# AdaLN matvecs in column groups, bias added in the spreading matmul, and a new order of the weight blocks

### What does this kernel compute?

```python
def adaln_params(cvec, w_ada, b_ada):
    mod = jax.nn.silu(cvec) @ w_ada + b_ada
    return split_cols(mod, (D_MODEL, D_MODEL, D_MODEL))
...
    shift, scale, gate = adaln_params(c, w_ada, b_ada)
    shift_c, scale_c, gate_c = adaln_params(c_ctx, w_ada, b_ada)
    hx = rms_norm(x, norm_w) * (1 + scale[:, None]) + shift[:, None]
    hc = rms_norm(ctx, norm_w) * (1 + scale_c) + shift_c
    px = hx @ w_in
    # then retention and grouped-query attention on px and the context's part,
    # gated, projected by w_o_ret and w_o_att, merged, projected by w_out
    x_new = x + gate[:, None] * out
```

### Which lines change?

The four blocks are loaded in the order ADA_ORDER = (2, 0, 3, 1), where index 0 and 1 are the halves of shift and 2 and 3 those of scale,, and the own tile's tokens are loaded behind the first block. Of the eight products of a block, product k goes to partitions 32*(k mod 4) and up of the output, that is to one of four groups of 32 columns of the array; the vectors are padded with zeros to 32 columns for that (vec_wide). VectorE copies these four partial sums out of PSUM as they are (take_sums). The spreading matmul then sums the four groups, with a pick of 128 rows, behind a second matmul that puts the bias into the same bank. norm_w is spread by two matmuls of its own (norm_bc), and (1 + scale) * norm_w is formed on 128 partitions. The first half of the own tile is shifted, scaled and transposed before the matvecs of the third and fourth block, the second half behind them.

```diff
@@ -112,6 +112,10 @@
 MASK_SLOTS = XT - 1 + 2 * CT
 
 
+ADA_SPLIT = 4
+ADA_ORDER = (2, 0, 3, 1)
+
+
 def core_constants(core):
 
     order = [core] + [t for t in range(XT) if t != core]
...
@@ -130,8 +134,9 @@
     rows4 += [(1, 0, 1, P * core + CTX - P * t) for t in range(CT)]
     rows4 += [(0, 1, -1, SEQ - P * core + P * t) for t in range(CT)]
     slots = np.repeat(np.array(rows4, np.float32).T[None], P, axis=0)
-    pick = np.zeros((2, 2, P), np.float32)
-    pick[0, 0], pick[1, 1] = 1, 1
+    pick = np.zeros((P, 2, P), np.float32)
+    for v in range(2):
+        pick[v::P // ADA_SPLIT, v] = 1
     return order, {"rope_in": rope, "dist_in": dist, "slots_in": np.ascontiguousarray(slots),
                    "ident_in": np.eye(P, dtype=np.float32), "pick_in": pick}
 
...
@@ -222,9 +227,13 @@
             ring.append(pair(m, "ring1", [P, KT, P]))
             xh = [sb(m, f"xh{i}", [P, D]) for i in range(2)]
             mod_rows = sb(m, "mod_rows", [P, 4, D])
+            with ExitStack() as a:
+                norm_bc = sb(a, "norm_bc", [P, D])
             kvst = [sb(m, f"kvst{i}", [P, 2 * ATT_KV_W]) for i in range(2)]
             kn = sb(m, "kn", [P, ATT_KV_W])
             rope_k = sb(m, "rope_k", [P, 4, AKV, AD // 2])
+            with ExitStack() as a:
+                vec_wide = sb(a, "vec_wide", [P, KT, P // ADA_SPLIT])
             rqT = pair(m, "rqT", [P, 2 * RH, P])
             junk = sb(m, "junk", [P, D], BF16)
             with ExitStack() as a:
...
@@ -387,6 +397,15 @@
         RG_SIDES = sum(name == "rg" for name, _ in SIDE)
         BC_BANKS = (2, 3, 4, 5, 6, 7, 2, 3)
         BC_ROWS = ((0, 0), (1, 0), (0, 1), (1, 1), (3, 0), (3, 1), (2, 0), (2, 1))
+        SHIFT_NO = {1: 1, 3: 2, 4: 3, 5: 4}
+        SCALE_NO = {0: 1, 2: 2, 6: 3, 7: 4}
+
+        def row_taken(eng, m):
+
+            if m in SHIFT_NO:
+                eng.wait_ge(shift_out, SHIFT_NO[m])
+            else:
+                eng.wait_ge(scale_out, SCALE_NO[m])
 
         def side_bank(e):
             return e % 4
...
@@ -437,7 +456,7 @@
             def load_ada(n):
                 for i in range(2):
                     at = slice(4 * i, 4 * i + 4)
-                    sp.dma_start(ada_block(n)[:, at, :], ada[n][:, at, :]).then_inc(ada_in[2 * n + i], 16)
+                    sp.dma_start(ada_block(n)[:, at, :], ada[ADA_ORDER[n]][:, at, :]).then_inc(ada_in[2 * n + i], 16)
 
             def load_w(n):
                 if SLOT[n] >= 5 and PREV[n] is None:
...
@@ -472,8 +491,8 @@
                 sp.dma_start(kv_rows[t], kvst[t % 2][:]).then_inc(kv_spilled[t % 2], 16)
 
             load_ada(0)
+            load_x(0)
             load_ada(1)
-            load_x(0)
             load_ada(2)
             load_ada(3)
             load_w(0)
...
@@ -579,6 +598,7 @@
                 pool.tensor_tensor(o[:, :, :, 0], rope_k[:, 0], rope_k[:, 1], ALU.subtract)
                 pool.tensor_tensor(o[:, :, :, 1], rope_k[:, 2], rope_k[:, 3], ALU.add).then_inc(k_ready, 1)
 
+            pool.memset(vec_wide[:], 0.0).then_inc(wide_zero, 1)
             for n in range(2):
                 lo_w(n)
             shift(1)
...
@@ -633,12 +653,15 @@
                               ret_log2_decay[0].rearrange("a h -> (a h)").partition_broadcast(P)),
                              (slot_tab[:], slots_in), (dist[:], dist_in)):
                 act.dma_start(dst, src).then_inc(small_in, 16)
-            act.wait_ge(vec_in_s, 16)
-            act.activation(vec_cols[:], vec_cols[:], ACT.Silu).then_inc(vec_ready, 1)
             for dst, src in ((norm_rows[:], norm_w[0].partition_broadcast(2)),
                              (b_rows[:], b_ada[0, 0:2 * D].partition_broadcast(2)),
                              (pick[:], pick_in), (ident[:], ident_in)):
                 act.dma_start(dst, src).then_inc(rows_in, 16)
+            act.wait_ge(vec_in_s, 16)
+            act.activation(vec_cols[:], vec_cols[:], ACT.Silu).then_inc(vec_ready, 1)
+            act.wait_ge(vec_ready, 1)
+            act.wait_ge(wide_zero, 1)
+            act.copy(vec_wide[:, :, 0:2], vec_cols[:].rearrange("p (v k) -> p k v", k=KT)).then_inc(wide_ready, 1)
             for dst, src in ((rope_own[:], rope_in[0]),
                              (qk_norm[:, 0, :], q_norm_w[0].partition_broadcast(P)),
                              (qk_norm[:, 1, :], k_norm_w[0].partition_broadcast(P))):
...
@@ -684,20 +707,22 @@
 
                 act.wait_ge(h_turned, t + 1)
                 if t == 1:
-                    act.wait_ge(rows_sum, 4)
+                    act.wait_ge(bc_done, 6)
                 if t == 2:
                     act.wait_ge(qn_turned, RH)
                 if t >= 3:
                     act.wait_ge(sc_done, t - 1)
                 act.copy(flat(hT(t)[0][:]), span(2 * (t % 2), 2)).then_inc(ht_hi, 1)
 
-            def rows_from_psum(m):
+            def shift_row(m):
                 act.wait_ge(bc_done, m + 1)
                 row, half = BC_ROWS[m]
-                act.copy(mod_rows[:, row, half * W:(half + 1) * W], ps[:, BC_BANKS[m], :]).then_inc(bc_out, 1)
+                act.copy(mod_rows[:, row, half * W:(half + 1) * W], ps[:, BC_BANKS[m], :]).then_inc(shift_out, 1)
 
             def kv_tile(t):
                 act.wait_ge(kv_done, t + 1)
+                if t == 0:
+                    act.wait_ge(scale_out, 4)
                 if t >= 2:
                     act.wait_ge(kv_spilled[t % 2], 16 * (t // 2))
                 src = ps[:, 4 + t % 2, :]
...
@@ -715,10 +740,13 @@
                 act.activation(stat_k[:, 1, t, :], stat_k[:, 1, t, :], ACT.Sqrt).then_inc(k_rms, 1)
 
             squares(0)
+            for half in range(2):
+                act.wait_ge(norm_done, half + 1)
+                act.copy(norm_bc[:, half * W:(half + 1) * W], ps[:, half, :]).then_inc(norm_out, 1)
+            root(0)
             for t in range(1, XT - 1):
                 mask_slot(mask_of(t), t - 1)
             hi_w(0)
-            root(0)
             hi_w(1)
 
             def high_own(half):
...
@@ -726,21 +754,17 @@
                 act.copy(flat(own[0][:, 4 * half:4 * half + 4, :]), ps[:, half, :]).then_inc(own_hi if half == 0 else ht_hi, 1)
 
             high_own(0)
-            for m in range(2):
-                rows_from_psum(m)
+            shift_row(1)
             high_own(1)
-            for m in range(2, 4):
-                rows_from_psum(m)
+            shift_row(3)
             hi_w(2)
             hi_w(3)
-            rows_from_psum(4)
-            rows_from_psum(5)
+            shift_row(4)
+            shift_row(5)
             hi_w(N_KV)
             squares(1)
             root(1)
             mask_slot(mask_of(XT - 1), XT - 2)
-            rows_from_psum(6)
-            rows_from_psum(7)
 
             def query(ch):
                 wait_used(act, 2 * ch + 1)
...
@@ -1026,20 +1050,36 @@
                 dve.wait_ge(ht_hi, t + 1)
                 dve.tensor_tensor(flat(hT(t)[1][:]), span(2 * (t % 2), 2), flat(hT(t)[0][:]).bitcast(F32), ALU.subtract).then_inc(ht_lo, 1)
 
-            def add_row(n):
-
-                if n == 0:
-                    dve.wait_ge(rows_in, 64)
+            def take_sums(n):
+
                 dve.wait_ge(ada_used, n + 1)
-                at = slice(n * W, (n + 1) * W)
-                if n < 2:
-                    ins = dve.tensor_tensor(ada_rows[:, at], ps[0:2, n % 2, :], b_rows[:, at], ALU.add)
-                else:
-                    step.then(dve.tensor_tensor(ada_rows[:, at], ps[0:2, n % 2, :], b_rows[:, at], ALU.add))
-                    ins = dve.scalar_tensor_tensor(out=ada_rows[:, at], in0=ada_rows[:, at], scalar=1.0,
-                                                   in1=norm_rows[:, (n - 2) * W:(n - 1) * W], op0=ALU.add, op1=ALU.mult)
-                ins.then_inc(rows_sum, 1)
-
+                dve.tensor_copy(ada_sums[:, n * W:(n + 1) * W], ps[:, 6 + n % 2, :]).then_inc(rows_sum, 1)
+
+            def scale_row(m):
+
+                row, half = BC_ROWS[m]
+                at = slice(half * W, (half + 1) * W)
+                dve.wait_ge(bc_done, m + 1)
+                dve.wait_ge(norm_out, half + 1)
+                dve.scalar_tensor_tensor(out=mod_rows[:, row, at], in0=ps[:, BC_BANKS[m], :], scalar=1.0, in1=norm_bc[:, at],
+                                         op0=ALU.add, op1=ALU.mult).then_inc(scale_out, 1)
+                dve.wait_ge(scale_out, SCALE_NO[m])
+
+
+            def own_half(half):
+                v = xh[0][:, half * W:(half + 1) * W]
+                scaled, ready = ((own_scaled, own_ready), (x_scaled, h0_ready))[half]
+                dve.wait_ge(bc_done, 2 * half + 1)
+                dve.scalar_tensor_tensor(out=v, in0=ps[:, BC_BANKS[2 * half], :], scalar=1.0, in1=v,
+                                         op0=ALU.add, op1=ALU.mult).then_inc(scaled, 1)
+                dve.wait_ge(bc_done, 2 * half + 2)
+                dve.wait_ge(scaled, 1)
```

(108 more changed lines are left out.)

### What does the profiler show before the change?

One profiled execution on the slowest core, in us unless ns is written; L12 is line 12 of the kernel. 1 busy time (PEld: TensorE's weight loads), 2 busy tenths in 40 slices (PEclk: granted clock), 3 DMA queues, 4 the chain that ended last, 5 costly groups with the idle time before them and its releaser, 6 DMA issues.

```text
span 499.9 us, 5105 instructions; the slowest of 8 cores (487.4 to 499.9 us)
## 1 busy us (share of the span) xinstructions
PE 447.1 (89%) x1972; PEld 343.1 (69%) x1972; DVE 268.1 (54%) x267; ACT 278.2 (56%) x380; POOL 201.2 (40%) x110
## 2 busy tenths in 40 slices
PE   2977996989999999999488989999999999997796
PEld 0112575777888888887366868888888887875575
DVE  0245555443346342248976466449984254577953
ACT  2894875643434242347487966549836554576530
POOL 0006110033655473003705745608867683305604
PEclk9998599899999999999879989899999999999879
DMA  7999279542532411579815434446565556899701
GB/s 203 300 313 344 79 236 312 204 152 83 167 123 73 151 63 64 176 255 318 300 43 213 168 110 190 185 153 224 204 189 196 154 247 252 298 335 364 307 0 43
DMA packets 22644, 97.39 MB, mean 195 GB/s; under 512 B 2646, under 2 KB 6616, under 8 KB 13658
## 3 DMA queue, kind: packets, MB, share of 16 engines
q1 hardware_dynamic: 21600, 96.42, 55.7%
q10 hardware_dynamic: 1020, 0.64, 0.5%
HBM read 88.67 MB, written 8.39 MB: 194 GB/s over the span
## 4 chain that ended last, share of the span: by engine, by line
PE 55%; DMA 15%; DVE 9%; issue 9%; ACT 6%; POOL 3%; POOLq 1%; SPq 1%; ACTq 0%
PE ps L1341 36%; PE ps L1609 11%; DMA w_raw<-stream_dram 10%; DMA ada<-ada_dram 5%; DVE w_lo L982 4%; PE ps L1353 3%; PE ps L1384 3%; ACT w_hi L630 3%; PE ps L1375 2%; POOL w_lo L556 2%; DVE soft L1178 1%; DVE sT_lo L1197 1%; ACT soft L852 1%; POOLq L141 1%; POOL xh L562 1%
## 5 line engine op out<-in xcount | busy, mean ns | idle before, releaser
L556 POOL TENSOR_TENSOR w_lo<-w_raw,w_hi 128x2048 fp32r<-128x2048 f32 x22 | 105.5, 4798 | 137.0 <-ACT w_hi L630 137.0
L630 ACT CAST w_hi<-w_raw 128x2048 fp32r<-128x2048 f32 x62 | 117.9, 1911 | 42.1 <-DMA w_raw<-stream_dram 42.0
L982 DVE TENSOR_TENSOR w_lo<-w_raw,w_hi 128x2048 fp32r<-128x2048 f32 x40 | 115.3, 2897 | 33.0 <-ACT w_hi L630 33.0
L1341 PE MATMUL ps<-w_hi,own_hi 128*128 128x512 f32 x120 | 49.6, 413 | 2.6 <-DVE w_lo L982 2.5
L1341 PE MATMUL ps<-w_lo,own_hi 128*128 128x512 f32 x120 | 48.2, 402 | 0.0
L1341 PE MATMUL ps<-w_hi,own_lo 128*128 128x512 f32 x120 | 48.2, 402 | 0.0
L617 POOL TENSOR_TENSOR hn_lo<-hn_raw,hn_hi 128x512 fp32r<-128x512 f32 x20 | 31.1, 1572 | 26.7 <-ACT hn_hi L911 26.7
L562 POOL TENSOR_TENSOR xh<-xh,mod_rows 128x1024 f32<-128x1024 f32 x9 | 21.5, 2390 | 48.2 <-DVE xh L1022 33.4
L1384 PE MATMUL ps<-ada,vec_cols 128*2 128x512 f32 x64 | 29.7, 624 | 12.5 <-DMA ada<-ada_dram 12.5
L1609 PE MATMUL ps<-p_hi,hn_hi 128*128 128x512 f32 x80 | 31.1, 389 | 0.0
L1609 PE MATMUL ps<-p_lo,hn_hi 128*128 128x512 f32 x80 | 31.1, 389 | 0.0
(11 more groups left out here) (217 smaller groups left out, 968.9 us busy)
## 6 DMA issues: line engine op xcount, KB each, us to landing
w_raw<-stream_dram SPq DMA_DIRECT2D x62, 1024.0 KB, 7.1
ada<-ada_dram SPq DMA_DIRECT2D x8, 1024.0 KB, 21.1
xh<-tokens_dram SPq DMA_DIRECT2D x10, 512.0 KB, 4.2
h_rows<-xh SPq DMA_DIRECT2D x10, 512.0 KB, 2.7
hn_raw<-h_rows SPq DMA_DIRECT2D x20, 256.0 KB, 2.9
kv_rows<-kvst SPq DMA_DIRECT2D x10, 256.0 KB, 2.1
k_raw<-kv_rows SPq DMA_DIRECT2D x1, 1280.0 KB, 6.6
v_raw<-kv_rows SPq DMA_DIRECT2D x1, 1280.0 KB, 10.1
```

The lines of the kernel that those rows point to most:

```text
L556: pool.tensor_tensor(w[SLOT[n]][1][:], w_raw(n), w[SLOT[n]][0][:].bitcast(F32), ALU.subtract).then_inc(w_lo_pool, 1)
L630: act.copy(w[SLOT[n]][0][:], w_raw(n)).then_inc(w_hi, 1)
L982: dve.tensor_tensor(w[SLOT[n]][1][:], w_raw(n), w[SLOT[n]][0][:].bitcast(F32), ALU.subtract).then_inc(w_lo_dve, 1)
L1341: ins = pe.matmul(out, stat[a], mov[b], start=start and k == 0 and i == 0, stop=stop and k == len(terms) - 1 and i == 2)
```

### How fast was the old version?

| what | value |
|---|---|
| runs of the kernel | 504.54, 501.53, 504.42 us (median 504.42) |
| span of the profiled execution, slowest core | 499.9 us (its own time is not listed apart; the cores span 487.4 to 499.9) |
| PE busy | 447.1 us, 89% of the span |
| DVE, ACT, POOL busy | 268.1, 278.2, 201.2 us |
| chain that ended last, by engine | PE 55%, DMA 15%, DVE 9%, issue 9%, ACT 6% |
| matvecs of AdaLN (line 1384) | 64 records, 29.7 us busy |
| bytes moved | 97.39 MB, mean 195 GB/s |

### What was expected?

The head was taken as bound by AdaLN weight transfers, then small steps to the first projection. Doubled spreading (1.8, 3.7, 1.9 us) made the fourth projection 5.2 us late, discounted to about 3.5: 507.5 us, range 499 to 512.5.

### What happened to the run time?

Change in run time: +1.6%.

The changed kernel takes 510.33 us (median of 4 runs, 509.23 to 511.57) against 503.17 us for the kernel before (501.53 to 504.54, 4 runs: the three of the table of before and one more). The ratio is 1.0157, with a 95% interval of 1.0108 to 1.0207: 8 us slower. Every ratio in this document is one of undisturbed runs against undisturbed runs of the kernel before on the same chip; where such a ratio is turned into a time, it is multiplied by 503.17 us.

What follows compares the result with a forecast made beforehand.

Steps and rivals of the forecast that it cites:

- That the matvecs' own time is not on the path: Kernel head: matvecs end near 38 us and the 4.57 us multiply goes, yet PE idles about 8 us before spreading.
- That the sums wait behind ScalarE: Kernel head: DVE takes sums 2 and 3 only behind own_lo, which waits for ScalarE; spreading begins near 46.6 us.
- That the clock halves: Spreading in the head: PE's idle of about 8 us halves its clock to 0.50; 3.4 us had been enough.
- The sum up to the first projection: Head: bias matmuls add about 1.8 us, then 3.7 before the first projection, which starts near 60.3 instead of 56.9.
- Behind the first projection: Between projections: doubled spreading adds 1.9 us; the fourth projection ends near 77.4 instead of 72.2, 5.2 us late.
- The discount for slack behind it: Behind the projections: slack was to absorb part of the 5.2 us delay, leaving about 3.5 us slower in all.
- The clock that might recover sooner: Spreading in the head: full-height matmuls might restore the clock sooner; shares the discount from 5.2 to about 3.5 us.
- The stated way to the other side: Head: these matmuls keep the clock up, projections run fast from 53.5 us, kernel ends near 500 us; no own chance given.
- within 1%: Whole kernel: time within 1% of the kernel before, chance 0.5; slower by over 1% had 0.35, faster 0.15.

### Why was the prediction right, and where its steps missed?

The main cause of the 8 us: the change adds eight bias matmuls of two rows to the chain of spreading matmuls in front of the projections, and there they do two things. They double the number of matmuls, and they keep TensorE's clock at half rate, so that each takes about 2.0 us instead of 1.05. With them left out the kernel took 0.9944 of the time before (the changed kernel 1.0157). With them kept in number and place but widened with zeros to 128 rows it took 0.9984. So of the 2.1% between with and without, 1.7% is what the two-row form costs; the other 0.4% lies within the intervals. Of the 8.0 us by which the fourth projection ended earlier with the widened form, about 6 are the clock and about 2 are that a two-row and a 128-row matmul in turn start 1.05 us apart and two of 128 rows 0.86; this split is my estimate from the steps between matmuls at either clock.

- **That the matvecs' own time is not on the path.** Right. The forecast was that the time saved there would turn into idle time. With the groups the last two matvecs took 6.0 us, with one column group 13.9 us, and the kernel took 1.0157 and 1.0126 of the time before. The time at which they end was missed: 42.4 us instead of 38, since they start only at 36.40 us, behind the transposes of the own tile's first half, and began at half clock (0.60 over these 6.0 us).
- **That the sums wait behind ScalarE.** Right. VectorE copies the third and fourth block's sums only behind own_lo, which waits for ScalarE's w_hi of the second streamed piece. The third sum was forecast to be spread from 46.6 us and was from 47.09. With the copies put ahead of own_lo the kernel took 1.0049 of the time before, 1.1% less than the changed kernel. That w_hi began between 41.7 and 46.8 us on the eight cores; on the core where it began last, the third sum was spread only from 50.59 us.
- **That the clock halves.** Right in the number (0.50 in the trace), incomplete in the reason. I put it to the idle time of PE alone. With one column group instead of four PE did not idle, and on three of eight cores the clock fell within the first four spreading matmuls, two-row and 128-row in turn. With the bias on 128 rows PE idled 6.79 us and the clock came back within 5.5 us of spreading, on all eight cores. On two cores of the kernel before, with no gap over 0.82 us, it fell behind four matmuls of two rows; with these widened to 128 rows it stayed on the cores without a long gap. So the idle time lets the clock fall, and the two-row matmuls keep it from coming back, from 47 to 65 us; they can also bring it down by themselves, but do not always: with one column group two cores kept 1.00 through all the spreading. The Trainium skill's TensorE: Matmul & The Clock Gate, section What's actually happening, says "the default state is throttled, and activity releases the throttle"; the traces agree (0.50 after 3.65 us of idle time, 1.00 again behind 128-row work), and show besides that 8.15 busy us of 8.20 released nothing where every other spreading matmul had two rows.
- **The sum up to the first projection.** Mis-sized: forecast at 60.3 us, it started at 62.16 on the slowest core. The terms that the forecast names (spreading 0.9 us earlier, 1.8 and 3.7 us more of matmuls, from 56.9) add up to 61.5 us; the 60.3 has another 1.2 us taken off without a term. The trace shows 0.45 us for the earlier start, 2.3 and 3.4 us more of matmuls, 0.9 us less since only four of the eight transposes stand there, and 0.9 us more since PE now waits for VectorE's addition ahead of them. The first of the two is above its 1.8 us because a two-row and a 128-row matmul in turn take 2.0 us each at half clock, and not the 1.85 of two alike. Behind the first projection the forecast was good: 1.9 us more, 1.7 measured. The fourth projection ended at 79.1 us, 6.9 us late instead of 5.2 (9.0 in the median of the cores, 79.6 against 70.6).
- **The discount for slack behind it.** Wrong: I took 1.7 us off, which gave 3.5 us. There was no slack. The next piece's load stands in its queue behind the store of the next tile, which waits for GpSimd's shift, so it began 9.0 us late (81.22 instead of 72.19 us) while its wait shrank only from 12.29 to 9.80 us. The delay was 7.5 us at the first projection, 8.6 us at the scores and 9.9 us late in the kernel, in the median of the cores. The clock that might recover sooner, the other reason for the discount, did not: it stayed at 0.50 until 65 us.

The time of 510.33 us is within the stated 499 to 512.5 us, but the point, 507.5 us, forecast 3 to 4 us of a loss that came to 8; "within 1%" was called the likeliest and the kernel is 1.57% slower. The stated way to the other side, that full-height matmuls keep the clock up, is what happened as soon as the bias matmuls were full-height too, and then the kernel took 0.9984 of the time before.

What stays open: how few rows a matmul may have before the clock stays down (only two and 128 were run), why some cores kept the full clock through two-row matmuls, and how much of the 0.4% left to the number of matmuls is real.

### What carries over to other kernels?

Read the granted clock beside the busy time before pricing a step: a stretch in which PE is full of small-row matmuls can run at half clock, and every matmul added to it costs double. Where a few rows must be spread over 128 partitions in front of dense work, filling the operands with zeros up to 128 rows costs no PE time (four such matmuls took 3.70 us, four of two rows 3.69) and can keep the clock up or bring it back: the kernel before took 1.3% less time with it, a part of which may be other timing on VectorE. And before making a step on PE faster, look at which engine's instruction releases the next one; here it was the order of two lines on VectorE.

### What did the runs show of the hardware?

- Fp32 matmuls of two rows (2 x 512) in turn with 128-row ones did not bring TensorE's clock back in 8 us of a full PE (0.50 from 54.0 to 62.2 us), and with no gap they could bring it down (1.12, 1.12, 1.12, then 1.67 to 1.79 us, on three cores of eight; two cores kept it). The 128-row spreading matmuls had zeros in nearly all of their entries, and behind them the clock came back all the same.
- Matmuls of one height take the same time whatever the height: four in a row took 3.69 us with two rows and 3.70 with 128 at the full clock, two took 3.78 us with either at half clock. A change of height costs extra: in turn they start 1.05 us apart at the full clock, alike 0.86, and 2.00 against 1.70 to 1.87 us at half clock.
- Four column groups of 32 do run at the same time: 16 matmuls of two blocks took 3.64 us at the full clock in the run with the bias on 128 rows, 13.90 us with one group. The Trainium skill's TensorE: Matmul & The Clock Gate, section Why this matters for your kernels, gives 2.38 times for three such tiles; here four gave 13.90 / 3.64 = 3.8 times.
